# Three sample tiles on one reading of the output projection, with their attention beside units 1 and 6

## The diff under test

Sample tiles 1, 2 and 3 share one reading of the output projection in each layer: its weight tiles are used for three tiles in turn, and two tiles of it at a time go to VectorE, which multiplies by the gate and adds to `x` for all three. Tiles 2 and 3 still share a reading of the query weights, now handed on chunk by chunk. The attention of tiles 1, 2 and 3 all lies beside the first halves of units 1 (layer 0) and 6 (layer 1). The shared output projection and tile 1's queries and choice lie beside the second halves of 1 and 6; the norms and queries of tiles 2 and 3 lie beside the first halves of 2 and 7. In layer 0, three quarters of the next layer's modulation tiles lie beside unit 2's first half and a quarter beside unit 1's second half (before, half and half). `ATTN = 99` leaves no step of the third attention to the second halves. The rest gives the kept tiles homes of their own.

```diff
@@ -42,6 +42,7 @@
 CV = 2
 KEPT = 16
 KEPT_BESIDE = 14
+ATTN = 99
 WG = 16
 NG = P // WG
 WCH = 2
@@ -51,7 +52,6 @@
 LEVELS = (1, 2, 4, 8, 16, 32, 64)
 MERGED = 5
 LV = len(LEVELS) + 2
-SHARED = {(1, 2), (3, 2)}
 BATCHES = [[(0, 1)], [(0, 4)], [(0, 1)], [(0, 3), (3, 4)]]
 
 
@@ -154,16 +154,24 @@
     return out
 
 
+def joined_tiles(p, t):
+
+    return (1, 2, 3) if p % 2 and t else (t,)
+
+
 def served(p, t):
 
-    return (t, t + 1) if (p, t) in SHARED else (t,)
+    return (2, 3) if p % 2 and t == 2 else (t,)
 
 
 def joined(p, t):
 
-    tiles = served(p, t)
-    return [(("outp", p, t, i), 5 * len(tiles)) for i in range(N_OUT // WCH)] \
-        + [step for a in tiles for step in ((("rms", p, a, 1), 4), (("norm", p, a, 1), 6))]
+    return [(("outp", p, t, i), 5 * len(joined_tiles(p, t))) for i in range(N_OUT // WCH)] + ffn_norms(p, t)
+
+
+def ffn_norms(p, *tiles):
+
+    return [step for a in tiles for step in ((("rms", p, a, 1), 4), (("norm", p, a, 1), 6))]
 
 
 def searched(p, t):
@@ -191,12 +199,12 @@
     return joined(p, 0) + first + scores[:1] + heads[:1] + second[:2] + heads[1:2] + second[2:] + scores[1:]
 
 
-def decided(p):
-
-    steps, heads = searched(p, 0), choice(p, 0)
+def decided(p, t=0):
+
+    steps, heads = searched(p, t), choice(p, t)
     half = N_WQ // WCH // 2
     first, second, scores = steps[:half], steps[half:2 * half], steps[2 * half:]
-    return joined(p, 0) + first + scores[:1] + woven(heads[:4], second) + scores[1:] + heads[4:]
+    return joined(p, t) + first + scores[:1] + woven(heads[:4], second) + scores[1:] + heads[4:]
 
 
 def spread(a, b, until=1.0):
@@ -258,22 +266,22 @@
                   modulations(0, 3 * SECT, N_ADA))
     out += alone([(("stores", 0), 0)] + opened(0))
     prompt_q = queries(2, 0)
-    beside_u = {1: attention(1, 1) + queries(1, 1)[:-2],
-                2: spread_pairs(attention(1, 3), modulations(1, N_ADA // 2, N_ADA)) + queries(1, 2),
+    beside_u = {1: attention(1, 1) + attention(1, 2) + attention(1, 3)[:ATTN],
+                2: spread_pairs(ffn_norms(1, 2, 3) + searched(1, 2), modulations(1, N_ADA // 4, N_ADA)),
                 3: keys_values(2) + spread_pairs(attention(2, 0), outputs(2)) + [(("keys", 1), 0), (("score", 1, 3, 0), 3), (("score", 1, 3, 1), 3)],
                 4: norms(3, 0) + projections(3, 0),
                 5: norms(3, 1) + projections(3, 1, 0, 12) + [(("fgate", 3, 3, 4), 4)]
                 + woven(scans(3, 3, 4), projections(3, 1, 12, N_IN)[:N_IN - 12]) + [(("rows", 3), 0), (("latn", 3), 15)]
                 + keys_values(3),
-                6: attention(3, 1) + queries(3, 1)[:-2], 7: attention(3, 3) + joined(3, 2)}
+                6: attention(3, 1) + attention(3, 2) + attention(3, 3)[:ATTN], 7: ffn_norms(3, 2, 3) + searched(3, 2)}
     beside_v = {0: keys_values(1)[KEPT_BESIDE:] + outputs(1) + attention(1, 0) + [(("keys", 1), 0)] + decided(1),
-                1: queries(1, 1)[-2:] + spread_pairs(choice(1, 1), spread_pairs(modulations(1, 0, N_ADA // 2), attention(1, 2))),
+                1: attention(1, 3)[ATTN:] + decided(1, 1) + modulations(1, 0, N_ADA // 4),
                 2: spread_pairs(choice(1, 2), norms(2, 0) + projections(2, 0, 0, 20)) + projections(2, 0, 20)
                 + scans(2, 0, 1),
                 3: [(("keys", 2), 0)] + spread_pairs(choice(1, 3), prompt_q[:-2]) + prompt_q[-2:] + choice(2, 0),
                 4: scans(3, 0, 3),
                 5: spread_pairs(attention(3, 0), outputs(3)) + [(("keys", 3), 0)] + decided(3),
-                6: queries(3, 1)[-2:] + spread_pairs(choice(3, 1), attention(3, 2)), 7: searched(3, 2) + choice(3, 2),
+                6: attention(3, 3)[ATTN:] + decided(3, 1), 7: choice(3, 2),
                 8: [(("score", 3, 3, 0), 3), (("score", 3, 3, 1), 3)] + choice(3, 3),
                 9: [(("y", u), 3) for u in range(NU - 5, NU - 1)]}
     for u in range(NU):
@@ -362,13 +370,18 @@
     if name == "pv":
         return {"tp": 1, "td": 1}
     if name == "outp":
-        n = len(served(a[0], a[1]))
+        n = len(joined_tiles(a[0], a[1]))
+        if n > 1:
+            turned = int(a[2] == 0)
+            return {"it": 1 + turned, "id": 1, "ia": turned, "tp": 2 * n * turned, "te": 2 * n * turned, "wu": WCH - 1}
         if a[2] == 0:
             return {"it": 1, "ia": 1, "tp": 2 * n, "te": 2 * n, "wu": WCH}
         return {"it": n, "id": n, "wu": WCH - 1} if a[2] == N_OUT // WCH - 1 else {"wu": WCH}
     if name == "wq":
         half = N_WQ // WCH // 2
         n = len(served(a[0], a[1]))
+        if n > 1:
+            return {"it": 1, "ia": 1, "wu": WCH - 1}
         return {"it": n, "ia": n, "wu": WCH - 1} if a[2] % half == half - 1 else {"wu": WCH}
     if name == "score":
         return {"it": 1, "ia": 1}
@@ -519,6 +532,7 @@
         ckvT = hflat[:, 1536:2816].rearrange("p (a b) -> p a b", a=2)
         mT = hflat[:, 3072:4096].rearrange("p (c t) -> p c t", t=P)
         mT2 = hflat[:, 0:1024].rearrange("p (c t) -> p c t", t=P)
+        mT3 = hflat[:, 1024:2048].rearrange("p (c t) -> p c t", t=P)
         wring = sb("wring", [P, WR, KC, P])
         wqb = sb("wqb", [P, 3, H * DQ])
         wkvb = sb("wkvb", [P, 2, H * P])
@@ -743,13 +757,20 @@
 
         def normed_home(p, t):
 
-            return mT2 if (p, t - 1) in SHARED else mT if p else mT0
+            return (mT, mT, mT2, mT3)[t] if p else mT0
 
         def query_home(p, t, half):
 
-            if (p, t - 1) in SHARED:
+            if p == 2 or t in (1, 2):
+                at = 1024 + 2048 * max(t, 1) + 1024 * half
+                return U[:, at:at + 1024].rearrange("p (a t) -> p a t", t=P)
+            if t == 3:
                 return (o, V)[half][:, :, :].rearrange("p a b -> p (a b)")[:, 512:1536].rearrange("p (a t) -> p a t", t=P)
             return qpT[:, 8 * half:8 * half + 8, :]
+
+        def rows_home(u):
+
+            return GT[:, 1:3, :].rearrange("p a b -> p (a b)") if u in (4, 9) else h2[:, u % 2, :]
 
         def n_small(p):
             return sum(3 * PASSES[i][0] for i in range(p + 1))
@@ -1117,10 +1138,18 @@
                                            vatt[:, a, hh * DK:(hh + 1) * DK], start=(a == 0), stop=(a == kt_n - 1))
                 ins.then_inc(C["tp"], 1)
 
-            def project_chunk(p, t, i, by, product):
+            def project_chunk(p, tiles, i, by, product):
 
                 nonlocal open_pair
-                tiles = served(p, t)
+                if len(tiles) > 1:
+                    out = pair(by)
+                    for j in range(WCH):
+                        wt = wtile()
+                        for n, a in enumerate(tiles):
+                            for c in range(KC):
+                                ins = product(out[:, (n * WCH + j) * P:(n * WCH + j + 1) * P], wt[:, c, :], normed_home(p, a)[:, c, :], c)
+                        ins.then_inc(C["it" if j == WCH - 1 else "wu"], 1)
+                    return
                 if i * WCH % 8 == 0:
                     open_pair = [pair(by) for _ in tiles]
                 for j in range(i * WCH, (i + 1) * WCH):
@@ -1139,15 +1168,15 @@
                     gate_row(0, g, l)
                     pe.wait_ge(C["hg"], before(k, "hg"))
                     pe.wait_ge(C["td"], freed["td"])
-                    for a in served(p, t):
+                    for a in joined_tiles(p, t):
                         transposes([o[:, a, c * P:(c + 1) * P] for c in range(4)])
                         transposes([att[:, a, c * P:(c + 1) * P] for c in range(4)])
                     copied()
-                project_chunk(p, t, i, "id", lambda out, w, m, c: nc.tensor.matmul(
+                project_chunk(p, joined_tiles(p, t), i, "id", lambda out, w, m, c: nc.tensor.matmul(
                     out, m, w, start=(c == 0), stop=(c == KC - 1)))
 
             def peer_queries(k, p, t, i):
-                project_chunk(p, t, i, "ia", lambda out, w, m, c: nc.tensor.matmul(
+                project_chunk(p, served(p, t), i, "ia", lambda out, w, m, c: nc.tensor.matmul(
                     out, w, m, start=(c == 0), stop=(c == KC - 1)))
 
             def sub_key_scores(k, p, t, i):
@@ -1285,11 +1314,11 @@
                     ins.then_inc(C["te"], 1)
                 if which:
                     u = U0[p] + t
-                    if u >= 2:
+                    if u >= 2 and u not in (4, 9):
                         act.wait_ge(C["hp"], 2 * (u - 1))
                     for i in range(2):
                         src = got_t(n + 2 + i)
-                        copy(h2[:, u % 2, 512 * i:512 * (i + 1)].rearrange("p (c t) -> p c t", t=P), src)\
+                        copy(rows_home(u)[:, 512 * i:512 * (i + 1)].rearrange("p (c t) -> p c t", t=P), src)\
                             .then_inc(C["te"], 1)
 
             def project(k, p, b, j):
@@ -1474,6 +1503,15 @@
                 copy(xn[:, :], got_pair(before(k, "it"))).then_inc(C["ia"], 1)
 
             def peer_queries(k, p, t, step):
```

(22 more changed lines are left out.)

## The computation

```python
h = rmsnorm(x) * (1 + scale1) + shift1
proj = h @ w_in                                  # 1024 -> 3232
o = hgrn2(proj, both directions)                 # 8 heads, 64x64 state
attn = latent_attention(proj, cached context)    # 8 heads, softmax over the keys
x = x + gate1 * (concat(o, attn) @ w_out)        # 1024 x 1024
h2 = rmsnorm(x) * (1 + scale2) + shift2
# PEER, for each token and each of 8 heads:
q = h2 @ w_q                                     # 1024 -> 2048
s1, s2 = q1 @ k1.T, q2 @ k2.T                    # 128 sub-keys each
idx, best = top 16 of all sums of top 16 of s1 and top 16 of s2
act = gelu(h2 . u[idx]); x = x + gate2 * sum(softmax(best) * act * v[idx])
```

## The kernel as it stood

| what | value |
|---|---|
| measured times | 4283.8, 4294.89, 4295.96 us; median 4294.89 |
| profiled execution | 4285.73 us, span 4283.9 us |
| PE (matmul) busy | 2668.0 us (62%) |
| DVE busy | 2646.9 us (62%) |
| POOL busy | 2437.7 us (57%) |
| ACT busy | 681.6 us (16%) |
| DMA moved | 1586.35 MB, mean 370 GB/s |
| of it by gathers (queue 0) | 1342.34 MB, 79.5% of 16 engines' span |

### Its profile

How to read it: one execution, slowest core, us unless ns; L and a number is a source line. 1 busy time by engine, 2 the same in 40 slices (tenths; PEclk the granted TensorE clock), 3 DMA queues, 4 the chain that set the end, 5 groups by cost and what they waited for, 6 DMA issues and landing times. The chain is left out here.

```text
span 4283.9 us, 53816 instructions
## 1 busy us (share of the span) xinstructions
PE 2668.0 (62%) x20166; PEld 1679.2 (39%) x20166; DVE 2646.9 (62%) x6585; ACT 681.6 (16%) x1516; POOL 2437.7 (57%) x2565
## 2 busy tenths in 40 slices
PE   7798767665777875066785665866576485045045
PEld 6657635353346642042372353435423451010000
DVE  3188762785457734976774487279647907981930
ACT  3314321111111102010102222201011100000000
POOL 0023354565654556756657755556576656777775
PEclk8899789667876897578788876976786686566567
DMA  7576699999999999999999998999999999999998
GB/s 290 217 262 214 206 346 370 341 396 400 419 375 382 372 419 355 407 389 419 373 417 387 379 410 327 385 357 390 397 414 387 399 386 381 419 419 405 419 420 361
DMA packets 456818, 1586.35 MB, mean 370 GB/s; under 512 B 71152, under 2 KB 73456, under 8 KB 455280
## 3 DMA queue, kind: packets, MB, share of 16 engines
q0 software_dynamic: 368640, 1342.34, 79.5%
q1 hardware_dynamic: 87920, 240.56, 14.8%
HBM read 1579.27 MB, written 3.44 MB: 369 GB/s over the span
## 5 line engine op out<-in xcount | busy, mean ns | idle before, releaser
L873 POOL DMA_INDIRECT ring<-in_peer_u,eidx x1280 | 1211.5, 947 | 1126.2 <-DVE dot L1883 646.5
L873 POOL DMA_INDIRECT ring<-in_peer_v,eidxT x1280 | 1225.8, 958 | 696.9 <-PE acc L1218 371.2
L1883 DVE CUSTOM_DVE_ANT_0 ring<-ring,acc 128x1024 f32<-128x1024 f32 x1280 | 1505.7, 1217 | 149.4 <-DMA ring<-in_peer_u,eidx 118.7
L1218 PE MATMUL acc<-ring,wz 128*32 128x512 f32 x5120 | 850.5, 753 | 439.2 <-DMA ring<-in_peer_v,eidxT 427.8
L1218 PEld LDWEIGHTS acc<-ring,wz 128*32 128x32 f32 x5120 | 132.4, 120 | 926.8 <-issue 887.1
L1150 PE MATMUL pp<-hT,wring 128*128 128x128 f32 x2304 | 300.8, 294 | 47.8 <-DMA wring<-in_w_q 46.4
L1150 PEld LDWEIGHTS pp<-hT,wring 128*128 128x128 f32 x2304 | 288.7, 208 | 89.5 <-DMA wring<-in_w_q 54.8
L921 PE MATMUL tb<-ident,gl 128*128 128x128 f32 x10 | 4.7, 474 | 457.4 <-DVE gl L1890 457.4
L1825 DVE MAX8 v<-lat 128x8 f32<-128x128 f32 x160 | 38.8, 284 | 316.0 <-ACT lat L1259 305.2
L957 PE MATMUL pp<-hT,wring 128*128 128x128 f32 (+2 forms) x768 | 203.1, 428 | 14.3 <-DMA wring<-in_w_in 10.0
L921 PEld LDWEIGHTS tb<-ident,gl 128*128 128x128 f32 x10 | 1.8, 181 | 459.8 <-DVE gl L1890 459.8
(11 more groups left out here) (279 smaller groups left out, 3621.6 us busy)
## 6 DMA issues: line engine op xcount, KB each, us to landing
wring<-in_w_q SPq DMA_DIRECT2D x123, 512.0 KB
wring<-in_w_in SPq DMA_DIRECT2D x110, 512.0 KB
wring<-in_w_ada SPq DMA_DIRECT2D x66, 512.0 KB
wring<-in_w_out SPq DMA_DIRECT2D x59, 512.0 KB
ring<-in_peer_u,eidx POOLq DMA_INDIRECT x1280
ring<-in_peer_v,eidxT POOLq DMA_INDIRECT x1280
ring<-in_w_ada SPq DMA_DIRECT2D x30, 512.0 KB, 6.7
ring<-in_w_in SPq DMA_DIRECT2D x15, 512.0 KB, 9.2
```

The source lines that it names most:

```text
L873: pool.indirect_dma_start(ring[:, G_SLOT[n], :], None, A[table], bass.IndirectOffsetOnAxis(ap=rows, axis=0),).then_inc(s_g[G_SLOT[n]], 16)
L1218: ins = nc.tensor.matmul(acc[32 * q:32 * q + 32, half * 512:(half + 1) * 512], wz[:, at:at + 32], row[:, half * 512:(half + 1) * 512], sta ...
L1883: v.tensor_tensor_reduce(rows, rows, acc[:, :], 1.0, 0.0, ALU.mult, ALU.add, dot[:, n:n + 1])\
```

## Timing with the edit

New time over old: 1.0096, so slower.

The kernel after takes 4335.68 us (median of 4 runs, 4320.28 to 4338.52) beside 4289.53 us before (median of 4): a ratio of 1.0096, with a 95% interval of 1.0075 to 1.0118. It is slower, by about 46 us. The profiled execution took 4335.83 us, with a span of 4334.0 us against 4283.9 before.

What follows compares the result with a forecast made beforehand. The prediction took VectorE and the saturated DMA engines as limits standing side by side in the first halves. Stage terms summed to about +6 us, with some 8 us added for stalls; it predicted 4308 us, range 4270 to 4342.

Steps and rivals of the forecast that it cites:

- VectorE as the limit: First halves of units 1 and 6: three attentions bring unit 1's VectorE work to about 195 us; about -4 us each.
- The way to a faster kernel: Quicker dot products and gapless second halves keep most of 21 us, about 4275 us; chance of over 0.3% faster 0.25.
- The stages that lose weights: Unit 7's first half -4 us and second half -22 (8.4 MB leave); unit 2's first half 0.
- the stalls in the second halves of units 1 and 6: Second halves +8 and +32 us, plus some 8 us for stalls from the projection-to-top-k chain now inside them.
- The 21 us of saved traffic: Output projection read once less in each of two layers, 8.4 MB, 21 us at about 400 GB/s; lost to idle DMA.

## Review

### Why the prediction fell short

**The main cause.** The second halves of units 1 and 6, which took over the shared projection and tile 1's queries and choice, grew by 33.9 and 53.8 us, and the first halves that gave the weights up won nothing. At 419 GB/s, the rate that unit 6's second half held for 88 us on end, the bytes of the two second halves (408 GB/s over 206.5 us and 402 over 173.9 before, 368 over 240.4 and 359 over 227.7 after) are worth an estimated 38 of these 87.7 us; the other 49 are time that the DMA engines lost beside the chain of projection, norm, queries, scores and top-k. The first halves of units 1 and 6 won nothing because three attentions beside one of them made VectorE its limit. They lost 12.6 MB each, the weights of the projection and the queries, some 30 us at 419 GB/s, and still took 197.3 and 196.5 us instead of 195.0 and 194.5, with VectorE busy for 182.8 of them and the DMA engines at 331 GB/s. Adding 19.8 us of reductions on VectorE lengthened such a half by 19.9 us; taking 12.8 us away shortened it by 12.9 us, and brought the kernel to 4313.66 us. What was won elsewhere, most of it in unit 7's second half (28.0 us) and unit 2's first (9.1), leaves some 50 us between the two profiled executions.

**VectorE as the limit: right, with its working off.** The prediction had the first halves of units 1 and 6 hardly shorter (-4 us each) although 12.6 MB left them, as an attention costs VectorE about 13 us; they grew by 2 us. It put VectorE's work in unit 1's first half at about 195 us. Measured were 182.8 us of work, 16.1 more than before, and 14.5 us of waits that it had not counted, mostly for TensorE and ScalarE inside the attentions; that the half came out near 195 is in part luck. The Trainium skill, in "VectorE: DVE Perf Modes", section "The TRN2 errata — SBUF-src ops pay a fixed extra latency per instruction", gives (N+151)/0.96 ns for an f32 add of two tensors of N elements. By that formula 640 elements take an estimated 824 ns, 128 take 291 and 1024 take 1224; the traces have 822 and 287 ns for the reductions and 1215 for the dot products, so it fits these too, to within 1.5%.

**The way to a faster kernel: did not come about.** It asked for dot products that get quicker while the DMA engines carry less, and for second halves that run without gaps once no attention lies beside them. The dot products took 1215 ns at 332 GB/s and 1217 ns over the kernel before; unit 6's second half ran at 359 GB/s, where it had run at 402.

**The stages that lose weights: about right.** Unit 7's second half was to fall by 22 us and fell by 28.0; its first half by 4, and fell by 1.8. Unit 2's first half was to stay and fell by 9.1.

**The step that failed: the stalls in the second halves of units 1 and 6.** These halves were priced by the bytes that arrive, at about 400 GB/s, +8 and +32 us, with "some 8 us for stalls" for the chain of projection, norm, queries, scores and top-k. Measured: +33.9 and +53.8 us, so 48 us above the two terms. The bytes were sized about right, an estimated 38 us against 40 (unit 1's +8 also took off some 8 us for the attention that leaves, though such an attention was called almost free in unit 6). The lost DMA time was not: about 49 us, where 8 were allowed.

The runs put this time on the chain, with the projection of three tiles at its head. In unit 6 the top-k began 128 us after the start of the half, 8 us before the change; the DMA engines ran at 303 GB/s beside the projection, and behind the row sums (the matmuls that add up the gathered rows) TensorE waited 7.6 us for the last of the top-k on VectorE, in unit 1 as in unit 6, where it had not waited before. Cut into 24 short steps, so that the gathers never stood for long behind a run of matmuls, unit 6's half went from 227.7 to 220.6 us only, and unit 1's from 240.4 to 242.9. Thinned out until most of the projection's stretch ran at 419 GB/s, unit 6's took 221.4 us: the row sums were done 18.7 us before its end (3308.2 against 3326.9 us), and TensorE waited 10.24 us for the top-k, in unit 1 16.77. What was won beside the projection was lost behind it. With one tile's projection instead of three unit 6's half took 205.5 us, and TensorE no longer waited there; with none it took 188.4 us at 416 GB/s, so that the bytes set its time. So with three tiles' projection in it the length of the chain sets the end of unit 6's second half, and bytes or TensorE alone do not. For unit 1 this is less clear: there twelve modulation tiles follow the top-k, and what they add was not taken apart. Nor did any run shorten the top-k itself.

**The 21 us of saved traffic.** The prediction saw them lost to idle DMA engines, which is what happened, and more. With the sharing alone undone the kernel took 4325.72 us against 4335.68 us with it: reading 8.4 MB less won nothing here. What the second halves of units 1 and 6 gave back without the two further tiles' projection (16.5 and 22.2 us) came back in the first halves of units 2 and 7 (24.7 and 12.5). Most of the loss against the kernel before therefore comes with the places of the steps and not with the sharing.

The likeliest time, 4308 us, was therefore 28 us too low: the cost of the bytes that moved stood in the rows, the larger cost of the chain was put at 8 us.

### What to carry to other kernels

Before work is gathered beside one stage, add up each engine there. In the kernel before, unit 8's first half, 159 us with nothing beside it, has DMA engines that never rest and VectorE busy for 155.8: it has no free side, and what the DMA engines are spared is lost as soon as VectorE has more to do than fits. A step that heads a serial chain has to be priced by when the chain's last step ends, not by its bytes alone. Whether such a step can be moved ahead at a profit is not shown: laid beside the first halves of units 1 and 6, the projection took 41.0 and 39.3 us off the second halves and put 42.7 and 44.5 on the first, and the kernel took 4347.53 us. Reading less is worth its bytes only where the transfers set the end.

### What the runs showed that had not been expected

A dot product on VectorE lasted the same at every rate at which the DMA engines moved beside it: 1214 ns at 302 GB/s (with the doubled reductions), 1215 at 332, 1214 at 356 (with the shortened ones), and 1214 at 378 in unit 7's first half before. Saturated stretches ran at 418 to 421 GB/s. The Trainium skill, in "DMA: Bandwidth & Descriptors", section "Where 436 GB/s comes from", has transfers between HBM and SBUF bound at about 358 GB/s by the HBM side, and the fabric at 435. The stretches here, with one core at work, lie well above the first and below the second, and the measurement decides.
